# Attention and output projection as one stage, with residual tiles kept in SBUF

**Trace summary.** How to read it: one execution, slowest core, us unless ns; L and a number is a source line. 1 busy time by engine, 2 the same in 40 slices (tenths; PEclk the granted TensorE clock), 3 DMA queues, 4 the chain that set the end, 5 groups by cost and what they waited for, 6 DMA issues and landing times. The chain is left out here.

```text
span 709.4 us, 12729 instructions; the slowest of 8 cores (700.7 to 709.4 us)
## 1 busy us (share of the span) xinstructions
PE 597.9 (84%) x3671; PEld 292.5 (41%) x3735; DVE 475.5 (67%) x1113; ACT 476.2 (67%) x726; POOL 324.5 (46%) x341
## 2 busy tenths in 40 slices
PE   0454889786679999996999999999999999998991
PEld 0342445643335555552344344434444333343440
DVE  2747863357766567775488678877887666566893
ACT  1201664545455466664899999999999999934563
POOL 5000000043234422214155665666777777714998
PEclk9997999789999999997899999999999999999996
DMA  8997651130019330008750000002333333118843
GB/s 180 201 154 217 135 85 35 37 56 1 1 12 151 20 62 1 1 2 60 131 81 1 31 1 1 1 1 86 111 114 115 116 119 116 61 35 301 286 180 148
DMA packets 31026, 61.15 MB, mean 86 GB/s; under 512 B 9680, under 2 KB 16848, under 8 KB 30768
## 3 DMA queue, kind: packets, MB, share of 16 engines
q1 hardware_dynamic: 15088, 46.21, 21.4%
q0 software_dynamic: 15872, 14.14, 14.3%
HBM read 57.71 MB, written 15.73 MB: 104 GB/s over the span
## 5 line engine op out<-in xcount | busy, mean ns | idle before, releaser
L1347 ACT ACTIVATE PT<-pair 128x1024 bf16<-128x1024 f32 x288 | 277.5, 1021 | 15.0 <-PE pair L1285 12.4
L1301 PE MATMUL pair<-PT,Vp 128*128 128x512 bf16 x566 | 169.3, 379 | 0.7 <-ACT PT L1347 0.3
L1285 PE MATMUL pair<-Q,Kh 128*128 128x512 bf16 x283 | 85.7, 384 | 3.3 <-DVE Q L1385 2.2
L1285 PE MATMUL pair<-Q,Kn 128*128 128x512 bf16 x280 | 83.7, 377 | 1.1 <-ACT PT L1347 0.4
L1301 PEld LDWEIGHTS pair<-PT,Vp 128*128 128x128 bf16 x576 | 55.5, 97 | 69.8 <-issue 2.2
L893 ACT ACTIVATE Cs<-Cst,Et 128x129 bf16<-128x129 f32 x128 | 41.1, 394 | 55.5 <-DVE Cst L974 55.5
L697 POOL TENSOR_TENSOR Vw<-Vtm,wt 128x516 bf16<-128x516 bf16 x36 | 37.6, 1047 | 73.0 <-PE pair L821 72.1
L786 PE MATMUL pair<-uT,WBb 128*128 128x512 bf16 x244 | 59.6, 384 | 0.8 <-issue 0.2
L1518 PE MATMUL pair<-wout,ycatT 128*128 128x512 bf16 x219 | 53.6, 385 | 0.4 <-issue 0.2
L1407 DVE RECIPROCAL rden<-rden 128x512 f32<-128x512 f32 x16 | 53.5, 3343 | 0.0
L279 PE MATMUL pair<-uT,rope 128*128 128x512 bf16 (+1 forms) x155 | 36.8, 396 | 15.5 <-ACT xmT L430 10.3
(11 more groups left out here) (227 smaller groups left out, 1116.9 us busy)
## 6 DMA issues: line engine op xcount, KB each, us to landing
xres<-x SPq DMA_DIRECT2D x16, 512.0 KB, 3.5
out<-xo SPq DMA_DIRECT2D x15, 512.0 KB, 2.7
res_scratch<-xres SPq DMA_DIRECT2D x14, 512.0 KB, 3.3
xin<-res_scratch SPq DMA_DIRECT2D x12, 512.0 KB, 5.1
ycatT<-w_ada POOLq DMA_DIRECT2D x4, 1024.0 KB, 28.3
extra<-x SPq DMA_DIRECT2D x6, 512.0 KB, 9.6
Kh<-x SPq DMA_DIRECT2D x6, 512.0 KB, 11.1
qnT<-x SPq DMA_DIRECT2D x4, 512.0 KB, 5.2
```

What stands on the lines that cost most here:

```text
L1285: m = eng.matmul(SC[g % 2][:, 512 * k:512 * k + 512], lhsT=Kp[hp % 2][a][:, kt * 128:kt * 128 + 128], rhs=Qp[P % 2][a][:], start=True, sto ...
L1301: m = eng.matmul(ACC[a], lhsT=Vp[hp % 2][:, kt, 64 * a:64 * a + 128], rhs=PT[g % 3][:, k, :], start=(kt == 0), stop=(kt == NT - 1))
L1347: eng.activation(out=PT[n % 3][:].rearrange("p k t -> p (k t)"), in_=SC[n % 2][:], func=AF.Exp, scale=ATT_SCALE).then_inc(a_exp, 1)
```

**Timings so far.**

| what | value |
|---|---|
| time, median of 3 runs | 710.9 us (710.58 to 711.33) |
| the profiled execution's own time | 710.9 us |
| its span on the slowest core (core 6) | 709.4 us |
| spans of the 8 cores | 700.7 to 709.4 us |
| busy: PE, DVE, ACT, POOL | 597.9, 475.5, 476.2, 324.5 us |
| ACT Exp, 128 x 1024 (L1347) | x288, mean 1021 ns |
| DVE RECIPROCAL rden, 128 x 512 (L1407) | x16, mean 3343 ns |
| POOL xo <- xo, lnb, 128 x 1024 (L1502) | x15, mean 2362 ns |
| DMA res_scratch <- xres, xin <- res_scratch | x14, x12, of 512 KB each |

**Reference program.**

```python
def hybrid_layer(...):
    ...
    att = block_attention(qn, qr, keys_n, keys_r, values)     # softmax, 8 heads
    ...
    y = mixer_output(att, z_a, h_f + flip_t(h_b), o_m, xc, z_m, mh_g, skip, w_out)
    h_new = layer_norm(ALPHA * h + gate * y) * ln_g + ln_b
    return h_new, hc

def mixer_output(att, z_a, h_cell, o_m, xc, z_m, mh_g, skip, w_out):
    hb = jax.nn.sigmoid(o_m) * h_cell...
    hb = layer_norm(hb per head) * mh_g + skip * xc
    return jnp.concatenate([att * silu(z_a), hb * silu(z_m)], axis=-1) @ w_out
```

**Change tried.** The block of output is merged into that of attention: the barrier between them goes, and with it the DRAM scratch. Each of the 16 residual tiles is loaded from x into a place of its own (homes), a part of uT, xcT, extra, kvnT, xres or gate_t whose former content has been used by then, and is prepared and kept there. Where such a place is no contiguous row, tile and PSUM are seen in four or eight pieces of 256 or 128 columns (fold). The rows lng and lnb go into the key tiles Kh (free after step 216), the outgoing tiles xo, now four, into rope2 and qnT. TensorE projects all 16 tiles in one loop. For the last group, ScalarE takes the reciprocal of rden as exp(-ln), in place of VectorE's. Tile 15 is finished by VectorE and ScalarE in two halves, without GpSimd.

```diff
+    st6o = [sbx(sa, "st6o%d" % i, [128, 2, 6]) for i in range(2)]
+    mvo = [sbx(sa, "mvo%d" % i, [128, 4]) for i in range(2)]
+    OBANK = [(bank_of[2 * i], bank_of[2 * i + 1]) for i in range(4)]
+    lng, lnb = Kh[0][:, 0:2 * D].bitcast(F32), Kh[1][:, 0:2 * D].bitcast(F32)
+    xo = [rope2[:, 0:D], rope2[:, D:2 * D], qnT[:, 0, :].bitcast(F32), qnT[:, 1, :].bitcast(F32)]
+
+    def rows_of(t):
+        return t.rearrange("p (a n) -> p a n", a=4)
+
+    homes = [uT[:, :, 1792:2048].bitcast(F32), uT[:, 4:8, 1280:1792].bitcast(F32), rows_of(xres[0][:]), rows_of(xres[1][:]),
+             xcT[:, :, 0:512].bitcast(F32), extra[:, 0:4, :].bitcast(F32), uT[:, :, 0:256].bitcast(F32),
+             xcT[:, :, 512:1024].bitcast(F32), gate_t, extra[:, 4:8, :].bitcast(F32), uT[:, 0:4, 256:768].bitcast(F32),
+             xcT[:, :, 1024:1536].bitcast(F32), uT[:, 4:8, 256:768].bitcast(F32), uT[:, 4:8, 768:1280].bitcast(F32),
+             rows_of(kvnT[:, 0:2 * D].bitcast(F32)), xcT[:, :, 1536:2048].bitcast(F32)]
+
+    def fold(t, j):
+        return t.rearrange("p (a n) -> p a n", n=128 if j in (0, 6, 8) else 256)
...
-    steps.append(("out", 0))
-    steps.append(("out", 1))
...
             def load(j):
-                eng.dma_start(out=xres[j % 2][:], in_=x_d[RES[j] * 128:RES[j] * 128 + 128, :]).then_inc(d_res[j % 2], 16)
+                eng.dma_start(out=homes[j], in_=fold(x_d[j * 128:j * 128 + 128, :], j)).then_inc(d_res[j], 16)
 
             load(0)
+            load(1)
+            load(2)
             e.wait_ge(d_gsc, 16)
             eng.dma_start(out=gate_t, in_=gate_d.rearrange("(o c n) -> o c n", o=1, n=128).partition_broadcast(128)).then_inc(d_gate, 16)
+            e.wait_ge(p_mx, 6)
+            load(4)
             e.wait_ge(p_prep, 7)
-            load(1)
-            for j in range(14):
-                e.wait_ge(p_prep, 16 + j)
-                eng.dma_start(out=res_d[RES[j] * 128:RES[j] * 128 + 128, :], in_=xres[j % 2][:]).then_inc(d_rst[j % 2], 16)
-                e.wait_ge(d_rst[j % 2], 16 * (j // 2 + 1))
-                load(j + 2)
+            load(3)
+            e.wait_ge(p_mx, 10)
+            load(5)
+            e.wait_ge(p_y, 4)
+            load(6)
+            e.wait_ge(p_mx, 18)
+            load(7)
+            e.wait_ge(p_prep, 15)
+            load(8)
+            e.wait_ge(p_mx, 22)
+            load(9)
+            e.wait_ge(p_y, 8)
+            load(10)
+            e.wait_ge(p_mx, 30)
+            load(11)
+            e.wait_ge(p_mx, 34)
+            load(12)
+            e.wait_ge(t_sc, 216)
+            eng.dma_start(out=lng, in_=rows_d[2:3, :].partition_broadcast(128)).then_inc(d_lng, 16)
+            eng.dma_start(out=lnb, in_=rows_d[3:4, :].partition_broadcast(128)).then_inc(d_lnb, 16)
+            e.wait_ge(p_y, 12)
+            load(13)
+            e.wait_ge(t_aux, ano["v", 3, 4] + 1)
+            load(14)
+            e.wait_ge(p_mx, 42)
+            load(15)
+            for lt in range(15):
+                e.wait_ge(p_xo, lt + 1)
+                eng.dma_start(out=out_d[lt * 128:(lt + 1) * 128, :], in_=xo[lt % 4]).then_inc(d_out[lt % 4], 16)
+            for hf in range(2):
+                e.wait_ge(v_xo, hf + 1)
+                eng.dma_start(out=out_d[1920:2048, HS[hf]], in_=xo[3][:, HS[hf]]).then_inc(d_out[3], 16)
+            for i in range(3):
+                e.wait_ge(d_out[i], 64)
+            e.wait_ge(d_out[3], 80)
...
-                e.wait_ge(v_end, 5 * P + 5)
+                if P < 15:
+                    e.wait_ge(v_end, 5 * P + 5)
+                else:
+                    e.wait_ge(a_div, 2)
                 eng.tensor_tensor(out=ycatT[:, hp, qs], in0=Oz[:], in1=rden[:], op=ALU.mult).then_inc(p_end, 1)
...
-                    xr, ti = xres[j % 2], RES[j] + 2
-                    e.wait_ge(d_res[j % 2], 16 * (j // 2 + 1))
+                    e.wait_ge(d_res[j], 16)
                     e.wait_ge(v_nmr, 1)
-                    eng.tensor_scalar(out=xr[:], in0=xr[:], scalar1=stats[:, ti, 1:2], scalar2=nmr[:, ti:ti + 1],
+                    eng.tensor_scalar(out=homes[j], in0=homes[j], scalar1=stats[:, j + 2, 1:2], scalar2=nmr[:, j + 2:j + 3],
                                       op0=ALU.mult, op1=ALU.add).then_inc(p_std, 1)
                     e.wait_ge(p_std, j + 1)
-                    eng.tensor_tensor(out=xr[:], in0=xr[:], in1=gA[:], op=ALU.mult).then_inc(p_prep, 1)
+                    eng.tensor_tensor(out=homes[j], in0=homes[j], in1=fold(gA[:], j), op=ALU.mult).then_inc(p_prep, 1)
...
+            e.wait_ge(d_lng, 16)
+            e.wait_ge(d_lnb, 16)
+            for lt in range(15):
+                o = xo[lt % 4]
+                e.wait_ge(a_sc[1], lt + 1)
+                eng.tensor_tensor(out=o[:, HS[1]], in0=o[:, HS[1]], in1=lng[:, HS[1]], op=ALU.mult).then_inc(p_lng, 1)
+                e.wait_ge(p_lng, lt + 1)
+                e.wait_ge(a_sc[0], lt + 1)
+                eng.tensor_tensor(out=o, in0=o, in1=lnb, op=ALU.add).then_inc(p_xo, 1)
...
             def output(lt):
-                e.wait_ge(a_exp, 288)
+                cs = slice(lt * 128, lt * 128 + 128)
                 e.wait_ge(p_prep, 15)
-                e.wait_ge(p_end, 13)
+                e.wait_ge(p_end, 13 + lt // 4)
                 e.wait_ge(p_y, lt + 1)
+                if lt < 2:
+                    e.wait_ge(a_exp, 288)
+                elif lt == 2:
+                    e.wait_ge(v_end, 79)
+                elif lt == 3:
+                    e.wait_ge(v_aux, vdone[-1])
                 for hf in range(2):
-                    pt = SC[lt][:, HS[hf]]
+                    pt = OBANK[lt % 4][hf]
+                    if lt >= 4:
+                        if hf == 0:
+                            e.wait_ge(v_dev, lt - 3)
+                        else:
+                            e.wait_ge(a_sc[1], lt - 3)
                     eng.matmul(pt, lhsT=ones_b[:], rhs=bhl[:, HS[hf]], start=True, stop=False)
                     for k in range(8):
-                        m = eng.matmul(pt, lhsT=ycatT[:, k, lt * 128:lt * 128 + 128], rhs=wout[:, k, HS[hf]], start=False, stop=(k == 7))
+                        m = eng.matmul(pt, lhsT=ycatT[:, k, cs], rhs=wout[:, k, HS[hf]], start=False, stop=(k == 7))
                     m.then_inc(t_out, 1)
 
             for what, n in steps:
@@ -1321,8 +1393,8 @@
                     score(n)
                 elif what == "pv":
                     product(n)
-                elif what == "out":
-                    output(n)
+            for lt in range(16):
+                output(lt)
...
+            e.wait_ge(v_end, 79)
+            eng.activation(out=rden[:], in_=rden[:], func=AF.Ln).then_inc(a_div, 1)
+            e.wait_ge(a_div, 1)
+            eng.activation(out=rden[:], in_=rden[:], func=AF.Exp, scale=-1.0).then_inc(a_div, 1)
+            e.wait_ge(v_aux, vdone[ano["qr", 3, 3]])
+            for lt in range(15):
+                mv, o = mvo[lt % 2], xo[lt % 4]
+                e.wait_ge(v_mv, lt + 1)
+                eng.activation(out=mv[:, 2:3], in_=mv[:, 0:1], func=AF.Copy, scale=-1.0).then_inc(a_rso, 1)
+                eng.activation(out=mv[:, 1:2], in_=mv[:, 1:2], func=AF.Ln, bias=LN_EPS).then_inc(a_rso, 1)
+                e.wait_ge(a_rso, 4 * lt + 2)
+                eng.activation(out=mv[:, 1:2], in_=mv[:, 1:2], func=AF.Exp, scale=-0.5).then_inc(a_rso, 1)
+                e.wait_ge(a_rso, 4 * lt + 3)
+                eng.activation(out=mv[:, 3:4], in_=mv[:, 2:3], func=AF.Copy, scale=mv[:, 1:2]).then_inc(a_rso, 1)
+                e.wait_ge(a_rso, 4 * lt + 4)
+                if lt >= 4:
+                    e.wait_ge(d_out[lt % 4], 16 * (lt // 4))
+                eng.activation(out=o[:, HS[1]], in_=OBANK[lt % 4][1], func=AF.Identity, scale=mv[:, 1:2],
+                               bias=mv[:, 3:4]).then_inc(a_sc[1], 1)
+                e.wait_ge(v_dev, lt + 1)
+                eng.activation(out=o[:, HS[0]], in_=o[:, HS[0]], func=AF.Copy, scale=mv[:, 1:2]).then_inc(a_sc[0], 1)
+            rs = mvo[1][:, 1:2]
+            e.wait_ge(v_mv, 16)
+            eng.activation(out=rs, in_=rs, func=AF.Ln, bias=LN_EPS).then_inc(a_rso, 1)
+            e.wait_ge(a_rso, 61)
+            eng.activation(out=rs, in_=rs, func=AF.Exp, scale=-0.5).then_inc(a_rso, 1)
+            e.wait_ge(a_rso, 62)
+            for hf in range(2):
+                e.wait_ge(v_dev, 16 + hf)
+                eng.activation(out=xo[3][:, HS[hf]], in_=xo[3][:, HS[hf]], func=AF.Copy, scale=rs).then_inc(a_sc[hf], 1)
...
-                elif what == "div":
+                elif what == "div" and n < 15:
...
-    sa.close()
...
-    lng, lnb = sbx(so, "lng", [128, D]), sbx(so, "lnb", [128, D])
-    xin = xres + [sbx(so, "xin%d" % i, [128, D]) for i in range(6)]
-    xo = [sbx(so, "xo%d" % i, [128, D]) for i in range(3)]
...
+            def deviation(lt, hf):
+                e.wait_ge(v_mv, lt + 1)
+                e.wait_ge(d_lng, 16)
+                if lt >= 4:
```

(58 more changed lines are left out.)

**Outcome.** New time over old: 0.9856, so faster.

The kernel after takes 701.5 us in the median of 4 runs, against 711.1 us for the kernel before on the same chip: a ratio of 0.9856 with a 95% interval of 0.9841 to 0.9871, so 1.4% faster, 9.6 us between the medians. The prediction was 698.9 us, with a range of 696.0 to 702.5.

What follows compares the result with a forecast made beforehand. GpSimd's late start, held back by the barrier, was taken to bound the kernel behind attention. TensorE's end at 688.1 plus 9.3 us gave a span of 697.4 against 709.4; predicted time 698.9 us, range 696.0 to 702.5.

Steps and rivals of the forecast that it cites:

- TensorE runs 16 tiles at 3.88 us without a stop, 62.1 us: Output stage: TensorE ends at 688.1, 5.5 us sooner, without the 3.22 us gap before 645.36 and the slower clock.
- GpSimd starts 8 us into the stage and keeps TensorE's pace: Output stage: GpSimd starts tile 0 near 634 instead of 647.30, then keeps TensorE's pace, its backlog gone.
- The reciprocal leaves the path of the first statistics: Start of output stage: without VectorE's reciprocal ahead, the first statistics come at about 632 in place of 636.87.
- The end trails TensorE by 9.3 us: End of kernel: tile 15's chain after TensorE's end, from add and statistics to store, counted at roughly 9.3 us.
- The premise that tile 14 on GpSimd ends no later: End of kernel: tile 14, finished on GpSimd, ends no later than tile 15's chain of roughly 9.3 us.
- The first output matmul stays at 625.96: End of attention: it is bound by ScalarE's Exp, nothing changed lies on that path, so the start stays at about 625.96.
- The forecast of 12.0 us less: Whole span: 697.4 us against 709.4, from TensorE's end at 688.1 plus 9.3 for the last tile's chain.
- The way to the other side: residual tiles in pieces slow the work: Strided residual tiles or late loads delay TensorE, 3 us on each of 16 groups, ending near 715 us; chance of slower 0.03.

**Why the prediction came out as it did.**

The main cause of the 10 us is the one that was argued: GpSimd, which multiplies and adds the rows lng and lnb into every outgoing tile, started late and needed 3.80 us a tile where TensorE needs 3.88, so that it could make hardly more than 1 us of it good over the stage; the change lets it start early enough. Measured from a core's first output matmul, GpSimd's first tile started at 20.6 us before and starts at 8.5 after, and that stretch to the core's end fell from 82.8 to 72.6 us, both means of eight cores. With only the two row loads moved into attention, in the old kernel with its barrier, scratch and reloads, GpSimd started at 14.5 and the stretch was 77.2 us, the time 705.2 us against 711.1. With the rows put back behind the old queue of reloads in the new kernel, it started at 16.9, and the stretch was 78.9, though TensorE never stopped. The traces say the same: in the kernel before and in the last-named one GpSimd does not pause once after its first tile, on any of the eight cores; in the kernel after it waits for ScalarE in every tile.

The three kernels in which GpSimd also works on the last tile lie close to one line: starts of 20.6, 14.5 and 10.7 gave 82.8, 77.2 and 73.6, each a start plus 62.2 to 62.9 us. But the third is already past the corner of that line. There (the new kernel with the last reciprocal on VectorE and tile 15 on GpSimd as before) GpSimd has caught up with TensorE by the thirteenth tile, and the end hangs on TensorE's end, 62.3 us in, and the 11.2 us that follow it.

The 10.2 us by part, each the difference of two kernels that ran:

| step | stretch, us | worth, us |
|---|---|---|
| before | 82.8 | |
| row loads moved into attention | 77.2 | 5.6 |
| barrier, scratch and reloads out, a fourth outgoing tile | 73.6 | 3.6 |
| tile 15 off GpSimd | 72.6 | 1.0 |
| last reciprocal on ScalarE | 72.6 | 0.0 |

The second step moved GpSimd's start by 3.8 us (14.5 to 10.7): the first statistics came 2.6 us sooner (10.92 to 8.35 after the first output matmul), and ScalarE's table load of 1.28 us in front of its first small operation is gone. The reloads are hardly part of it by their traffic, which cost 0.1 us when it was added to the new kernel alone. But 0.3 of the 3.6 us comes from two of the eight cores, where in the old kernel with its rows early the store of tile 0, behind reloads on the queue, was waited for until 8.0 us after its issue (on one of the two) and held up the fourth tile, which uses the same buffer, so that GpSimd lost 1.4 to 1.5 us. On the other six cores GpSimd never paused, so a fourth outgoing tile had nothing to give it there; it was not tried by itself, nor were the barrier and the reloads taken out one by one.

Point by point:

- **TensorE runs 16 tiles at 3.88 us without a stop, 62.1 us.** Right: 62.3 (628.09 to 690.41), with a granted clock of 1.00 of full speed, the 2.4 GHz level, from 630 to 690. Before, TensorE stood still from 642.14 to 645.36 and the granted clock then fell to 0.67 (third figure from the end in this row of the kernel before, from 645 to 650):

```profile
645.00:650.00 5.00, 4.42 (x14) 1.81 (x16) 5.00 (x11) 3.55 (x11) 2.49 (x2) 0.67 1.03 418
```

  With only the rows early the stop and the low clock were gone too, and yet the stretch was 4.6 us longer than after the change: TensorE's stop was not what the time hung on.
- **GpSimd starts 8 us into the stage and keeps TensorE's pace.** Right: 8.5.
- **The reciprocal leaves the path of the first statistics.** It does, and it brings GpSimd's start 2.2 us forward (10.7 to 8.5); but it is worth nothing that can be seen (0.02 us). Row loads issued late in the new kernel, with nothing ahead of them, put the start at 10.7 and cost nothing either. With such a start GpSimd, a little quicker per tile than TensorE, has caught up by the thirteenth tile at the latest, and its multiply of tile 14 starts 64.35 us into the stretch with either of these edits, as it does after the change.
- **The end trails TensorE by 9.3 us.** This is the term that was mis-sized: it took 10.2. (Its parts as listed add up to 9.5, so 0.2 was lost in the adding.) The two adds of lnb on VectorE took 2.50 us where about 2 stood in the sum. One by one (duration in ns: least, median, most):

```profile
L1575 DVE TENSOR_TENSOR qnT<-qnT,Kh x2: 678/1288/1897, 694.9 to 696.7; 128x512 f32<-128x512 f32 x2
```

  The first took 1.90 us and the second 0.68. The first started while GpSimd's add of tile 14 ran, from 693.91 to 696.26. The premise that tile 14 on GpSimd ends no later held, but not that it is no concern of the last tile. From the end of the last add (697.41) to the core's end the store took 3.2 where 2.5 stood; the aggregate, ScalarE's small operations, deviations and scales between the statistics and the adds took 2.3 where 3.0 stood.
- **The first output matmul stays at 625.96.** On the slowest core it came at 628.09, 2.1 us later, but not through the change: attention takes as long as it did (first to last start of its Exp 289.1 us on that core both times, 335.0 to 624.1 and 337.2 to 626.3), and over the eight cores the first output matmul came at 622.7 in the mean before and 623.2 after. The slowest core is the one that comes to this stage last, by chance of the part ahead of it.
- **The forecast of 12.0 us less.** The stage gave 10.2. Of the difference, 1.2 is the trail and TensorE's 0.2 (72.6 against 71.4 in the sum), and 0.6 is that I took the stage of one core, 83.4, for that of all, 82.8. The median time fell by 9.6.
- **The way to the other side: residual tiles in pieces slow the work.** They do not. The preparation of a tile in pieces takes what that of a whole row took before (1.19 and 2.35 us), as the source view of the new kernel's two operations shows (duration in ns: least, median, most; first and last start):

```profile
L1272 POOL TENSOR_SCALAR uT<-uT,stats,nmr x7: 1186/1193/1203, 477.3 to 600.7; 128x1024 f32<-128x1024 f32 x7
```

```profile
L1275 POOL TENSOR_TENSOR uT<-uT,gA x7: 2350/2352/2359, 478.7 to 602.0; 128x1024 f32<-128x1024 f32 x7
```

VectorE's add of such a tile takes 0.70 us for 512 columns, as before, and the source view has no wait of GpSimd for a load before the preparation of any tile.

**What to carry to other kernels.**

When one engine's pace almost equals that of the engine feeding it, its start decides the end: look for what releases its first piece of work, not at its share of the span (46% for GpSimd here, in both kernels). Two loads that everybody waits for belong ahead of the bulk on a queue, and best into a space that falls free before the stage begins; the bulk itself may cost next to nothing. And ask of each part how much of its head start can still be seen at the end: here the last 2 us of it could not, as the engine had time to catch up. Whether it has shows in the trace: it waits for the engine ahead of it again.

**What the runs showed of the hardware that was not expected.**

- **In this kernel the barrier brought a table load with it.** ScalarE used Exp in attention and Ln, Exp, Copy and Identity in the output stage. As two blocks, the second began with a table load of 1.28 us, right when GpSimd was waiting for ScalarE; as one block the trace has none after attention's first, even where the long Ln and Exp were taken out again. The Trainium skill (ScalarE activation tables: per-element evaluation and per-set limits, Table sets in the compiler and the runtime) says that the back end places the table loads per block, for the longest run that it can; the traces agree.
- **VectorE and GpSimd adds with both inputs in SBUF stretch each other, and the one that starts second pays.** The add of lnb to half a tile took VectorE 0.69 us at 695.17 in the old kernel with its rows early, where it was the first to start, and GpSimd's add that began 0.04 us later took 2.84 us instead of 2.35. In the kernel after, where GpSimd's add was already running, VectorE's took 1.90 us, and the next one, with GpSimd done, 0.68. The Trainium skill (SBUF — State Buffer, Who interferes with whom) says that a VectorE instruction with two SBUF inputs contends with a GpSimd instruction that reads SBUF; these numbers agree with it.
- **Doubling the transfers of the stage, from 132 to 270 GB/s, moved no engine.** It lengthened the stretch by 0.1 us.
